# Streamed weights fetched as pairs of pieces: 1 MB a transfer in place of 512 KB, the buffer unchanged

### What is the reference?

```python
h = rms_norm(x, lp["norm1_g"])
proj = h @ lp["w_in"] + lp["b_in"]
...
att = window_attn_prompt(q, k, v, sinks)        # or window_attn_sample
rw, wkv_t, shift_t = rwkv7_time_mix(proj[..., OFF_B:OFF_GATE], wkv0, shift0, lp)
merged = gate_a * (att @ lp["w_up_a"]) + gate_b * (rw @ lp["w_up_b"])
x = x + merged @ lp["w_o"]
h2 = rms_norm(x, lp["norm2_g"])
# peer_ffn: per token 8 heads x 16 experts out of 16384
q = xt @ w_query                                # then scores by sub_keys, top 16
u = expert_u[idx]
v = expert_v[idx]
act = gelu(einsum("thkd,td->thk", u, xt))
y = einsum("thk,thkd->td", gate * act, v)      # sum over heads and experts
```

### What does the change do?

Two neighbouring pieces are laid side by side in HBM, so that each partition's share of both is 8 KB in one run. One transfer of 1 MB fills half of the buffer; it is started when the second of the two pieces that lay there has been used. TensorE's wait for a piece becomes a wait for its pair. The buffer keeps its size of four pieces, and the pieces are used in the same order.

```diff
-        self.w_in = self.sems(*[f"w_in{n}" for n in range(WBUF)])
+        self.w_in = self.sems(*[f"w_in{n}" for n in range(WBUF // 2)])
...
     def weights_sp(self, e):
         i = self.i
-        for n in range(NBK * PIECES):
-            q, piece = divmod(n - WBUF, PIECES)
-            if n < WBUF:
+        for pair in range(NBK * PIECES // 2):
+            q, piece = divmod(2 * pair + 1 - WBUF, PIECES)
+            if 2 * pair < WBUF:
                 yield -1.0
             else:
                 S = START[q]
...
-            e.dma_start(self.W[:, n % WBUF, :, :], i["w_all"][n % PIECES]).then_inc(self.w_in[n % WBUF], 16)
+            at = 2 * pair % WBUF
+            e.dma_start(self.W[:, at:at + 2, :, :], i["w_all"][pair % (PIECES // 2)]
+                        ).then_inc(self.w_in[at // 2], 16)
...
             def weight(piece):
                 n = PIECES * q + piece
-                e.wait_ge(self.w_in[n % WBUF], 16 * (n // WBUF + 1))
+                e.wait_ge(self.w_in[n % WBUF // 2], 16 * (n // WBUF + 1))
                 return self.W[:, n % WBUF, :, :]
...
-        "xT": x.T, "x": x, "w_all": np.stack(pieces),
+        "xT": x.T, "x": x, "w_all": np.stack(pieces).reshape(PIECES // 2, 2, P, KT, P).transpose(0, 2, 1, 3, 4),
```

### What did one profiled run look like?

The page is one execution under the profiler, slowest core; times in us unless marked ns, Lnnn a source line. Parts: engine busy times, 40 slices in busy tenths (PEclk is TensorE's granted clock), DMA queues, the critical chain, the costliest instruction groups (busy, mean ns, idle before and its releaser), DMA issues.

```text
span 4079.0 us, 42422 instructions
## 1 busy us (share of the span) xinstructions
PE 3146.9 (77%) x13113; PEld 2107.1 (52%) x13113; DVE 2887.5 (71%) x5771; ACT 1522.9 (37%) x4071; POOL 1524.0 (37%) x1346
## 2 busy tenths in 40 slices
PE   6767758985977899877878798868668778776666
PEld 5756547764734667455536565546335456442221
DVE  2313778655887889766878788678668677587676
ACT  3212433332454345323553345234443235233232
POOL 0101254112336653322355533324355443334443
PEclk8888779998988999888989999979789779888988
DMA  4178745788997899999988899999879889999998
GB/s 150 33 254 303 272 178 191 271 325 339 394 358 294 344 368 418 395 388 366 402 331 345 349 374 420 393 379 415 331 280 379 344 339 406 393 420 420 413 421 333
DMA packets 262963, 1379.80 MB, mean 338 GB/s; under 512 B 33913, under 2 KB 70521, under 8 KB 126402
## 3 DMA queue, kind: packets, MB, share of 16 engines
q0 software_dynamic: 152064, 1107.36, 67.4%
q1 hardware_dynamic: 110674, 269.74, 17.9%
HBM read 1345.31 MB, written 32.70 MB: 338 GB/s over the span
## 4 chain that ended last, share of the span: by engine, by line
PE 35%; DMA 25%; DVE 17%; issue 8%; POOL 5%; ACT 4%; SPq 1%; DVEq 0%; POOLq 0%; ACTq 0%
DMA ring<-in_uv_dram,expert_id 16%; PE acc L2316 10%; DMA weights_in<-in_w_all_dram 6%; PE front L814 5%; PE front L1070 5%; DVE ring L2203 5%; DVE y_dve L2102 3%; PE front L1125 3%; POOL ring L2077 2%; PE front L1088 2%; DMA score_rows<-score_out 2%; PE front L1006 1%; DMA s_unit<-score_rows 1%; PE front L795 1%; PE front L996 1%
## 5 line engine op out<-in xcount | busy, mean ns | idle before, releaser
L2077 POOL DMA_INDIRECT ring<-in_uv_dram,expert_id x1056 | 1237.3, 1172 | 2368.6 <-PE acc L2316 1327.2
L2203 DVE CUSTOM_DVE_ANT_0 ring<-ring,h_tile 128x1024 f32<-128x1024 f32 x1056 | 1296.2, 1244 | 362.1 <-DMA ring<-in_uv_dram,expert_id 291.6
L2316 PE MATMUL acc<-ring,diag 128*128 128x512 f32 (+1 forms) x2460 | 1277.2, 660 | 268.6 <-ACT diag L2281 177.1
L2316 PEld LDWEIGHTS acc<-ring,diag 128*128 128x128 f32 (+1 forms) x2460 | 483.2, 207 | 848.7 <-issue 485.5
L2102 DVE SCALAR_TENSOR_TENSOR y_dve<-ring,weights,y_dve 128x1024 f32<-128x1024 f32 x432 | 566.7, 1312 | 59.4 <-ACT weights L2269 49.0
L2263 ACT ACTIVATE acts<-dots 128x2 f32<-128x2 f32 x528 | 107.3, 203 | 861.6 <-DVE dots L2203 802.2
L814 PE MATMUL front<-hT,weights_in 128*128 128x257 f32 (+6 forms) x1600 | 311.5, 352 | 27.8 <-DVE hT L1533 23.0
L1125 PE MATMUL front<-h2T,weights_in 128*128 128x256 f32 (+2 forms) x1280 | 266.9, 367 | 65.6 <-DMA weights_in<-in_w_all_dram 64.2
L814 PEld LDWEIGHTS front<-hT,weights_in 128*128 128x128 f32 (+2 forms) x1600 | 267.1, 192 | 83.5 <-DVE hT L1533 26.2
L1125 PEld LDWEIGHTS front<-h2T,weights_in 128*128 128x128 f32 x1280 | 231.7, 211 | 109.4 <-issue 86.5
L2269 ACT ACTIVATE weights<-acts,gate 128x1 f32<-128x1 f32 x1056 | 254.1, 288 | 17.2
(11 more groups left out here) (347 smaller groups left out, 4162.5 us busy)
## 6 DMA issues: line engine op xcount, KB each, us to landing
weights_in<-in_w_all_dram SPq DMA_DIRECT2D x340, 512.0 KB, 8.5
ring<-in_uv_dram,expert_id POOLq DMA_INDIRECT x1056, 11.6
s_unit<-score_rows SPq DMA_DIRECT2D x66, 128.0 KB, 10.2
score_rows<-score_out SPq DMA_DIRECT2D x64, 128.0 KB, 9.6
sub_keys<-in_sub_keys_dram SPq DMA_DIRECT2D x5, 1024.0 KB, 19.7
h_tile<-in_final_g_dram SPq DMA_DIRECT2D x9, 512.0 KB, 8.2
x_rows<-in_x_dram SPq DMA_DIRECT2D x8, 512.0 KB, 12.8
x_rows<-x_rows SPq DMA_DIRECT2D x8, 512.0 KB, 10.4
```

The source lines that it names most:

```text
L2077: e.indirect_dma_start(out=self.ring[:, kk % RING, :], out_offset=None, in_=self.i["uv"], in_offset=bass.IndirectOffsetOnAxis(ap=self.idx[ ...
L2203: n = e.tensor_tensor_reduce(part, part, self.hrow[:, m % 2, :], 1.0, 0.0, ALU.mult, ALU.add, self.dot[:, z, k:k + 1])
L2316: z = e.matmul(self.acc[0:n, d, :], self.diag[:, (at - 1) % 4, 0:n], self.ring[:, kk % RING, D + d * 512:D + (d + 1) * 512], start=first, ...
```

### How fast was the old version?

| | |
|---|---|
| time, median of 3 runs | 4082.61 us (4077.95 to 4084.01) |
| profiled execution: span | 4079.0 us |
| TensorE busy | 3146.9 us (77%) |
| VectorE busy | 2887.5 us (71%) |
| moved by the transfer engines | 1379.80 MB, mean 338 GB/s |
| shares of the chain that ended last | TensorE 35%, transfers 25%, VectorE 17% |
| of these, transfers into the ring of expert rows | 16% |
| of these, transfers into the weight buffer | 6% |

### Did it help?

The edit cost 0.98% of the run time.

The change made the kernel slower by 1.0%: 4119.73 us (median of 4 runs, 4113.04 to 4130.03) against 4080.28 us (4 runs, 4075.98 to 4084.01), a ratio of 1.0098 with a 95% interval of 1.0081 to 1.0116. That is 39.5 us more. Transfers into the weight buffer are now 11% of the chain that ended last, 6% before.

A forecast was written before the change was run, and what follows sets the result against it. The change was taken to act where TensorE takes weights, 68 pieces in each of five blocks, with front work alone setting block 0's pace. Terms +9 +21 +20 -9, about +41 us, gave 4123 us, range 4060 to 4185.

The forecast's parts named there:

- Cost of the shorter lead in block 0's merge: Block 0's merge: two pair buffers turn once in 4.0 us against 3.2, over 12 pairs, about +9 us.
- Block 0's output projection and queries: Block 0's output and query stages: with 10 to 13 us landings, a piece every 3.8 us against 2.9, 24 pieces, +21 us.
- The four later blocks: Blocks after block 0: each of 38 waits (148 us) grows by up to a piece's time; +40 us, half absorbed, +20.
- Gain of the larger packets: Weight transfers: half of 43,520 packets removed at about 13 ns each, at most 18 us, perhaps 9 on the path.
- The prediction's own way to the other side: Weight landings: 8 KB packets take gather-sized turns, pair lands in nearly 8.5 us, a third of waits goes; 4030 us; faster 0.22.

### Why was the prediction right, and where two of its terms were wrong?

The forecast was 4123 us and slower; measured were 4119.7 us. Main cause: TensorE loses lead on its weights. A pair is fetched only when both old pieces are used, and neither new piece may be used before the whole pair has landed, so the waits of its products for weights grew from 26 (107.4 us) to 58 (172.7 us). With these two parts alone, at the old runs of 4 KB, the kernel took 4200.9 us against 4080.0, 121 us more. The runs of 8 KB, the third part, took 81 us off again, which leaves the 39.5 us measured.

- **Cost of the shorter lead in block 0's merge, forecast +9 us: right in mechanism and size, partly by luck.** From the merge's first weight product to the output projection's first it took 54.9 us in place of 46.2, +8.7. The chain shows the forecast mechanism: a pair used for 3.8 us, then a landing of 4.8 us that began only at that use's end. The sum had 4.7 us for the landing and 3.2 for the use. The use was misread: the stretch of 38.8 us held 344 of the stage's 384 products, 21.5 pieces and not 24, so a piece took 1.8 us and not 1.6, and the same sum would have given +6.6 us. The landing was built from 3.4 us for 512 KB, the least of the whole trace, and 1.3 us for the second half; in this stage the medians were 4.5 us for 512 KB and 4.9 for 1 MB.
- **Block 0's output projection and queries, forecast +21 us: wrong.** They took 135.7 us in place of 133.7, up to block 1's first weight product: +2 us. The step that failed took 10 to 13 us landings as if they grew with the transfer and set the pace of 24 pieces in a row. Only a few of these waits lie on the chain, and a landing of 1 MB there took 11.7 and 13.0 us, hardly more than the 10.1 and 13.3 us of 512 KB. The projection of block 0, which had no term, brought about 4 us instead.
- **The four later blocks, forecast +20 us net: right in size, but it was not the lead alone.** They brought 24 us (from 14.5 to 38.8 us late). It was taken to be 40 us of longer waits, half absorbed; from stage to stage the delay grew by 39 us in sum and 15 were made up. The waits that it started from, 38 with 148 us, add up TensorE's products and its weight loads, which can be idle at the same time; the products alone waited 26 times, 107.4 us. And the 39 us are what the 8 KB runs left: with runs of 4 KB the last query product came 126.7 us late.
- **Gain of the larger packets, forecast 9 us: wrong by a factor of nine.** The estimate charged a packet 13 ns besides its bytes. That is not what a long run buys here. Beside the gather, whose rows are 8 KB, 1 MB landed in 9.7 us with runs of 8 KB, in 11.4 with 4 KB and in 13.7 with 2 KB in one and the same stage; without the gather in 4.9, 4.9 and 5.3. The whole kernel took 4119.7, 4200.9 and 4297.0 us. The prediction's own way to the other side, that 8 KB packets take as large turns as the gather's and a pair lands in nearly the time of a piece, was right about the landing (9.2 us against 8.5) and too small to win: it pays for two thirds of the lead. That turns are its cause fits these numbers and was not shown.
- **So the sum held by luck, because two terms were too small on opposite sides:** lead, 50 us forecast and 121 measured; packets, 9 us forecast and 81 measured.

How the lead's 121 us divide: with both pieces fetched late but each waited for by itself, 29 us; with each piece refilled at once but both waited for, 58 us; together, at the same 4 KB runs (and one transfer in place of two), 121 us, more than the 87 of the parts. That the parts add up to more fits a slack that the first part uses up, but this was only argued. A deeper buffer of three pairs, which should give lead back, was not tried.

The Trainium skill, in "DMA: Bandwidth & Descriptors", section "Queues, rings and completion order", says that each engine goes round the queues that have work and switches only between packets. The traces agree in direction: landings of 9.7, 11.4 and 13.7 us beside the gather for runs of 8, 4 and 2 KB, against 4.9 to 5.3 us alone. The profile counts one packet for each run; whether that is what the page calls a packet, no run here shows. The same page, under "Measured", advises transfers of at least 1 MB for bandwidth, from measurements of transfers issued by GpSimd. The traces agree for the transfer itself (1 MB landed in 9.2 us, 512 KB in 8.5), yet here going from 512 KB to 1 MB in an unchanged buffer cost the kernel 39.5 us.

### What carries over to other kernels?

Larger transfers into a buffer of fixed size are bought with lead: look at how long one refill takes against how long the pieces still in the buffer last, in the fastest stage, and merge only the waits first, which moves no byte: here that cost 58 us, a sign of the price and not its size. Where a stream of weights shares the transfer engines with a gather, let its run to a partition be as long as the gather's row, for here shorter runs landed later; judge that by landings inside the stages where both are busy, since the medians over the whole span (9.2, 9.8 and 9.5 us for runs of 8, 4 and 2 KB) hide it. A forecast that meets the measured total is not yet an explanation; only taking the parts out one by one showed that two large terms had partly cancelled.

### What was not expected of the hardware?

- The length of a partition's run counts only under contention: halving it from 8 to 4 KB moved nothing in block 0's merge (landing 4.9 us both times), but 81 us over the whole kernel.
- A wait that moves no byte cost 58 us: with the old transfers, and TensorE held until two pieces had landed, the kernel took 4138.2 us against 4080.0.
- TensorE's granted clock fell with its waits. In block 2's merge it was 1.00 of full speed (2.4 GHz) with 8 KB runs, 0.95 on average with 4 KB and 0.89 with 2 KB, where its products waited for weights for 4.9, 11.0 and 25.8 us; their busy time rose from 109.07 to 113.26 and 116.17 us. In slices of 5 us at the last of these waits with 2 KB runs, TensorE stood idle, the clock was at 0.50 (1.2 GHz) there and in the slice after, and then back at 1.00 (window, length, busy time of products, weight loads, VectorE, ScalarE and GpSimd, granted clock, share and GB/s of the transfer engines):

```profile
1731.00:1736.00 5.00, 0.00 (x0) 0.00 (x0) 2.27 (x3) 1.01 (x1) 0.00 (x0) 0.50 1.03 426
1736.00:1741.00 5.00, 3.88 (x9) 3.20 (x10) 0.00 (x0) 0.00 (x0) 0.00 (x0) 0.50 0.97 394
1741.00:1746.00 5.00, 5.00 (x20) 3.61 (x19) 0.00 (x0) 3.15 (x7) 0.75 (x1) 1.00 0.04 15
```

A late weight is thus paid for a second time in slower products, by the busy times an estimated 4 to 7 us in this stage.
